# Loading one chunk of query weights as sixteen transfers of eight partitions each

## The diff under test

The load of chunk 3, one transfer of 128 partitions x 16 KB, becomes sixteen transfers of 8 partitions x 16 KB, issued by SyncE one after the other. Bytes, source, destination and the place in SyncE's list are the same. All sixteen count up a semaphore of their own, and TensorE waits for their sum.

```diff
             def weights(chunk):
                 s = place[chunk][0]
-                pe.wait_ge(w_full[s], 16 * arrival(chunk))
+                if chunk == ("pq", 0, 3):
+                    pe.wait_ge(sem("last_queries_in"), 16 * 16)
+                else:
+                    pe.wait_ge(w_full[s], 16 * arrival(chunk))
                 return slot(chunk)
...
+                if chunk == ("pq", 0, 3):
+                    for n in range(16):
+                        part = slice(8 * n, 8 * n + 8)
+                        sp.dma_start(dst[part, :], src[part, :]).then_inc(sem("last_queries_in"), 16)
+                    continue
                 sp.dma_start(dst, src).then_inc(w_full[s], 16)
```

## The program it belongs to

```python
def _peer(h, w_query, sub_keys, expert_u, expert_v):
    ...
        q = (xb @ w_query).reshape(PEER_BLOCK, PEER_HEADS, 2, PEER_HALF)
        s = jnp.einsum('mhpd,hpnd->mhpn', q, sub_keys).astype(jnp.float32)
        ...
        g = jax.nn.softmax(top, axis=-1)
        act = jax.nn.gelu(jnp.einsum('mhkd,md->mhk', expert_u[idx], xb).astype(jnp.float32))
        w = (g * act).astype(xb.dtype)
        return jnp.einsum('mhk,mhkd->md', w, expert_v[idx])
```

## Baseline

| What | Value |
|---|---|
| Time, median of 3 runs | 1292.64 us |
| Time of the profiled execution | 1291.1 us |
| Its span | 1289.0 us |
| PE busy | 1152.2 us, 89% |
| DVE busy | 860.6 us, 67% |
| ACT busy | 313.5 us, 24% |
| POOL busy | 328.5 us, 25% |
| DMA queue q0 (gathers) | 269.63 MB, 50.4% of 16 engines' span |
| DMA queue q1 (loads) | 120.68 MB, 25.0% of 16 engines' span |

### One profiled run, no edit

One profiled execution on the slowest core, in us unless ns is written; L12 is line 12 of the kernel. 1 busy time (PEld: TensorE's weight loads), 2 busy tenths in 40 slices (PEclk: granted clock), 3 DMA queues, 4 the chain that ended last, 5 costly groups with the idle time before them and its releaser, 6 DMA issues.

```text
span 1289.0 us, 14563 instructions
## 1 busy us (share of the span) xinstructions
PE 1152.2 (89%) x5048; PEld 691.6 (54%) x5048; DVE 860.6 (67%) x2306; ACT 313.5 (24%) x1008; POOL 328.5 (25%) x285
## 2 busy tenths in 40 slices
PE   8999999999999989999999999989777877778777
PEld 5876668867855677864556555445322322223222
DVE  2747745275545767873688777777778777777655
ACT  0115300234211122330233222232222222222222
POOL 0000000000001000000244445455644454554430
PEclk9999899999999999999999999999999999999999
DMA  8762155842343547632899999999999999999995
GB/s 340 306 257 74 58 196 204 310 161 95 123 196 137 211 160 269 245 131 98 321 423 422 416 424 424 425 423 423 423 424 422 423 423 425 423 422 423 424 424 213
DMA packets 54824, 391.23 MB, mean 304 GB/s; under 512 B 8120, under 2 KB 10680, under 8 KB 15840
## 3 DMA queue, kind: packets, MB, share of 16 engines
q0 software_dynamic: 37792, 269.63, 50.4%
q1 hardware_dynamic: 16960, 120.68, 25.0%
HBM read 389.22 MB, written 1.07 MB: 303 GB/s over the span
## 4 chain that ended last, share of the span: by engine, by line
PE 53%; DMA 33%; DVE 10%; ACT 2%; issue 1%; POOL 0%; SPq 0%; DVEq 0%; ACTq 0%
PE bank L541 20%; DMA wring<-peer_uv_in,arena 14%; PE bank L547 13%; PE bank L1124 9%; DMA arena<-peer_uv_in,arena 7%; DMA const<-peer_uv_in,arena 7%; DMA hT<-peer_uv_in,arena 5%; PE bank L576 2%; DVE arena L1601 2%; DVE arena L1609 1%; PE bank L769 1%; PE bank L613 1%; PE bank L599 1%; DVE arena L2317 1%; PE bank L741 1%
## 5 line engine op out<-in xcount | busy, mean ns | idle before, releaser
L1124 PE MATMUL bank<-arena 128*128 128x512 f32 x460 | 217.7, 609 | 47.4 <-ACT arena L1568 46.9
L1124 PE MATMUL bank<-wring,arena 128*128 128x512 f32 x340 | 162.8, 613 | 39.2 <-ACT arena L1568 37.9
L547 PE MATMUL bank<-hT,wring 128*128 128x256 f32 (+1 forms) x1088 | 188.6, 332 | 0.8 <-ACT arena L1346 0.8
L547 PEld LDWEIGHTS bank<-hT,wring 128*128 128x128 f32 x1088 | 169.3, 192 | 27.2 <-issue 12.4
L2317 DVE CUSTOM_DVE_ANT_0 arena<-arena 128x1024 f32<-128x1024 f32 x115 | 140.2, 1222 | 52.3 <-DMA arena<-peer_uv_in,arena 52.1
L2422 POOL DMA_INDIRECT arena<-peer_uv_in,arena x114 | 132.0, 1158 | 161.3 <-PE bank L1124 133.2
L1124 PEld LDWEIGHTS bank<-arena 128*128 128x128 f32 x460 | 83.9, 192 | 163.8 <-issue 89.2
L2387 POOL TENSOR_TENSOR small<-small,const 128x1 f32<-128x1 f32 (+3 forms) x18 | 16.1, 897 | 585.8 <-DVEq L1613 264.3
L541 PE MATMUL bank<-wring,hT 128*128 128x256 f32 (+2 forms) x544 | 157.9, 447 | 0.6 <-DVE arena L1601 0.6
L2317 DVE CUSTOM_DVE_ANT_0 wring<-wring,arena 128x1024 f32<-128x1024 f32 x85 | 103.9, 1224 | 44.0 <-DMA wring<-peer_uv_in,arena 43.8
L1124 PEld LDWEIGHTS bank<-wring,arena 128*128 128x128 f32 x340 | 62.6, 193 | 127.9 <-issue 66.2
(11 more groups left out here) (237 smaller groups left out, 1272.7 us busy)
## 6 DMA issues: line engine op xcount, KB each, us to landing
wring<-w_in SPq DMA_DIRECT2D x22, 2048.0 KB, 10.2
wring<-ada_in SPq DMA_DIRECT2D x12, 2048.0 KB, 8.4
wring<-wo_in SPq DMA_DIRECT2D x5, 2048.0 KB, 8.3
wring<-cmp_in SPq DMA_DIRECT2D x2, 2048.0 KB, 8.1
wring<-br_in SPq DMA_DIRECT2D x2, 2048.0 KB, 8.6
arena<-pq_in SPq DMA_DIRECT2D x2, 2048.0 KB
wring<-pq_in SPq DMA_DIRECT2D x2, 2048.0 KB, 8.3
wring<-w1b_in SPq DMA_DIRECT2D x2, 1120.0 KB, 7.5
```

The source lines that it names most:

```text
L547: ins = pe.matmul(bank[:, at:at + n_tok], w[:, k, col:col + P], rhs[:, k, :], start=(k == 0), stop=(k == KC - 1))
L1124: ins = pe.matmul(sums_of[half][:, :], diag[:, at % NDIAG, :], v_row[slot_of[at]][:, half * 512:(half + 1) * 512], start=(n == 0), stop=(n ...
```

## Timing with the edit

The edit cost 2.4% of the run time.

The changed kernel takes 1324.92 us (median of 4 runs, 1320.31 to 1328.43) against 1292.23 us before (4 runs); the ratio is 1.0244 with a 95% interval of 1.0197 to 1.0290. The profiled execution took 1321.58 us with a span of 1319.4 us, 30.4 us more than the 1289.0 us of before. Bytes and work are the same.

A forecast was written before the change was run, and what follows sets the result against it. The prediction took the DMA engines to bound the kernel in the expert layer: 1292.6 us, plus 4.95 for the doubled share on eight engines, plus about 0.5 for extra issues, gives 1298 us, range 1292.5 to 1303.5.

The forecast's parts named there:

- the DMA engines set the pace and their lost time is missing at the end: Expert layer during chunk 3's load: DMA engines 90% busy or more at 416 to 425 GB/s; lost engine time stays lost.
- a transfer of eight rows takes eight engines: Chunk 3's load: a 16 KB row moves as one packet, so eight rows occupy at most eight engines.
- a doubled share on eight engines: Chunk 3's load: the same eight engines carry all sixteen transfers, 9.9 us each in place of 4.95, adding 4.95 us.
- The sum: Whole kernel: 1292.6 + 4.95, and about 0.5 us for the extra issues, gives 1298 us.
- The other term of the sum: SyncE's extra issues for the sixteen transfers: about 0.5 us added to the kernel's time.
- TensorE may come a little late and the queued gathers cover it: TensorE at chunk 3's first use: weights a few microseconds too late, covered by about fourteen queued gathers.
- The way to the other side: Chunk 3's load: transfers spread over all sixteen engines in turn, time stays about 1293 us; no separate chance given.

## Looking back

### Why the prediction was wrong

The prediction was 1298 us, with 1303.5 at most; measured were 1324.92 us against 1292.23 before. The main cause is that each of the sixteen transfers writes into only eight neighbouring partitions: with partitions four apart in their place, 22 of the 32 us came back.

- **That the DMA engines set the pace and their lost time is missing at the end: right.** While the load ran, 44 us, they moved 190 GB/s in place of 424, and 280 in the 15 us after. The transfers not made in that time are worth 29.4 us of the 30.4 us by which the profiled span grew.
- **That a transfer of eight rows takes eight engines: right.** The sixteen transfers added 112 small packets, which is 16 x 8 completions less the sixteen of the single transfer. The Trainium skill, "DMA: Bandwidth & Descriptors", section "Why a DMA increments its semaphore by 16 and not by 1", gives eight engines for eight partitions; the trace agrees with these 112 packets.
- **That the only cost is a doubled share on eight engines, 4.95 us, with every row as quick as ever: this step failed.** The sum priced a row of 16 KB by the rate of all engines together, wherever it lands, and put any slowing of the rows at nothing. In the single transfer a load row took 0.611 us and a gather row 0.309; in the changed kernel the medians are 1.355 and 0.725 us, at a DMA busy share of 1.02, and the 44 us of slow rows cost 24.3 of the 30.4 us. The doubled share is real but the smaller part: when the load is through, the rate is at about half for a while (from 767.5 to 774 us gather rows come at half their usual number, each at its usual 0.309 us), and the 15 us from 762 to 777 us lose 5.1 us in all, close to the 4.95 forecast. When eight transfers of sixteen partitions spread the share equally, that part was gone, and the kernel still took 1308.03 us. The other term of the sum, 0.5 us for the extra issues, had no row behind it: the sixteen issues took 5.36 us together, and the load was not held back by them.
- **The main cause is the narrow destination.** With the same sixteen transfers of eight rows, but each into partitions four apart in place of neighbours, the kernel took 1303.1 us: 22 of the 32 us came back. With the destination kept and the source rows spread over HBM in its place it took 1321.88 us. So what slows the rows is that a transfer's eight engines write into eight neighbouring partitions, and the gathers beside them are slowed as well. The Trainium skill, "SBUF — State Buffer", section "Door 1: The DMA port swizzle", puts four neighbouring partitions on one port of SBUF and has about 27 GB/s for a port. Eight neighbours reach two ports; my estimate from that figure, for one such transfer at a time, is 54 GB/s, or 39 us for 2.1 MB. The trace agrees roughly: the load landed 48.8 us after its first issue, with gathers beside it.
- **That TensorE may come a little late and the queued gathers cover it: wrong in size, without weight for the time.** It waited 26.89 us for the weights. But when the same load's first use came twelve rows later, nothing waited for the weights and the kernel took 1324.7 us.
- **The way to the other side** (the transfers spread over all engines in turn, 1293 us) did not come about. The 112 packets give eight engines a transfer, but not which eight; that the same eight carried all sixteen transfers is read from the stretch after the load: there the DMA share fell to 0.50 (from 768.5 to 772 us), and with eight transfers of sixteen partitions no such stretch followed.

Open is the split of the 10 us that remain with partitions four apart. The trace of that run shows two main parts: the transfers to partitions 64 to 127 at 280 GB/s for 15 us (5.1 us lost), and then 10 us at 289 GB/s (3.2 us lost) with a DMA share of 0.72. The second part looks like the doubled share. For the first, that the load's eight engines met gathers of the other eight engines in partitions 64 to 127 would fit, and is argued only: no record says which engine wrote which partition. So it also stays open how much of the changed kernel's loss is the narrowness alone and how much is which engine writes where; spread over partitions 64 to 127 a row still took 0.960 us, between the 0.611 of the single transfer and the 1.355 of neighbours. The path by which a jam at a few partitions reaches every gather is open too.

### What to carry to other kernels

When you split a load, keep each transfer spread over the partitions: here the partitions that a transfer touched decided how fast its rows went, and in a stretch that transfers filled, the narrow ones slowed the gathers beside them. A DMA share near 1 does not say that the engines move what they can (here it was 1.02 at 190 GB/s and 1.01 at 424); read it together with the GB/s. Where the DMA engines set the pace, an engine's long wait in the timeline may be only where the loss becomes visible: move its need, and see whether the time moves.

### What the runs showed of the hardware that was not expected

A jam at a few partitions is not private to the engines that write there: the median gather row went from 0.309 to 0.725 us although a gather spreads over all 128 partitions, and the whole core fell to 190 GB/s.

With partitions four apart, transfers of eight rows on eight engines ran at full speed row by row while they wrote partitions 0 to 63 (615 ns a row, 406 GB/s), and took over half more a row in 64 to 127 (960 ns, 280 GB/s).

After its wait of 26.89 us TensorE ran sixteen matmuls in 3.78 us that usually take it 1.95. The granted clock was 0.50 from 764 to 768.5 us, the lower of its two levels of 1.2 and 2.4 GHz, after TensorE had run nothing from 738 to 764 us; from 772 us on it was 1.00 again.
